# Modulation weights multiplied unsplit in fp32, in four column groups, through buffers of their own

**Profiler page.** How to read it: one execution, slowest core, us unless ns; L and a number is a source line. 1 busy time by engine, 2 the same in 40 slices (tenths; PEclk the granted TensorE clock), 3 DMA queues, 4 the chain that set the end, 5 groups by cost and what they waited for, 6 DMA issues and landing times.

```text
span 2309.6 us, 29146 instructions
## 1 busy us (share of the span) xinstructions
PE 2105.8 (91%) x11911; PEld 1764.5 (76%) x11911; DVE 1093.0 (47%) x1744; ACT 917.4 (40%) x1501; POOL 93.5 (4%) x169
## 2 busy tenths in 40 slices
PE   5999999999998898989999997898999777899989
PEld 4788999978885666768888865657999676688757
DVE  4335332434345674254443234445664596434653
ACT  4334232434342343253332124444553434533553
POOL 4100000000001000010000001000000100000000
PEclk9999999999998899989999997898999888778867
DMA  8433334335553242223333320403666542233201
GB/s 244 138 121 92 118 121 136 107 112 152 167 175 117 73 128 74 73 64 100 92 100 92 93 76 14 119 0 105 185 181 174 163 126 75 58 80 94 83 10 37
DMA packets 397220, 246.62 MB, mean 107 GB/s; under 512 B 28199, under 2 KB 393237, under 8 KB 397088
## 3 DMA queue, kind: packets, MB, share of 16 engines
q1 hardware_dynamic: 390672, 228.46, 33.8%
q0 software_dynamic: 6096, 16.11, 2.1%
q10 hardware_dynamic: 320, 0.20, 0.0%
HBM read 239.46 MB, written 5.24 MB: 106 GB/s over the span
## 4 chain that ended last, share of the span: by engine, by line
PE 82%; DVE 9%; ACT 4%; DMA 3%; issue 2%; POOL 0%; SPq 0%; DVEq 0%; ACTq 0%; POOLq 0%
PE bank L388 18%; PE bank L389 17%; PE bank L390 17%; PE bank L443 4%; PE bank L445 3%; PE bank L444 3%; PE bank L878 3%; DVE t L355 2%; DMA t<-in_ada_w 2%; DVE t L1785 2%; PE bank L1072 1%; PE bank L954 1%; PE bank L1932 1%; PE bank L560 1%; PE bank L2132 1%
## 5 line engine op out<-in xcount | busy, mean ns | idle before, releaser
L388 PE MATMUL bank<-t,t 128*128 128x512 f32 (+1 forms) x2308 | 819.2, 355 | 37.6 <-DVE t L611 23.4
L389 PE MATMUL bank<-t,t 128*128 128x512 f32 (+1 forms) x2308 | 798.6, 346 | 0.0
L390 PE MATMUL bank<-t,t 128*128 128x512 f32 (+1 forms) x2308 | 797.8, 346 | 0.0
L355 DVE TENSOR_TENSOR t<-t,t 128x1024 fp32r<-128x1024 f32 (+3 forms) x454 | 524.6, 1173 | 533.7 <-ACT t L346 533.6
L346 ACT ACTIVATE t<-t 128x1024 fp32r<-128x1024 f32 (+3 forms) x454 | 458.4, 1017 | 581.2 <-PE bank L390 389.1
L388 PEld LDWEIGHTS bank<-t,t 128*128 128x128 f32 x2308 | 451.4, 196 | 109.0 <-issue 45.4
L389 PEld LDWEIGHTS bank<-t,t 128*128 128x128 f32 x2308 | 453.5, 197 | 49.8 <-issue 2.9
L390 PEld LDWEIGHTS bank<-t,t 128*128 128x128 f32 x2308 | 452.5, 196 | 49.2
L443 PE MATMUL bank<-t,t 128*128 128x256 f32 (+1 forms) x672 | 196.5, 292 | 7.0 <-DVE t L698 3.6
L444 PE MATMUL bank<-t,t 128*128 128x256 f32 (+1 forms) x672 | 194.3, 289 | 0.0
L445 PE MATMUL bank<-t,t 128*128 128x256 f32 (+1 forms) x672 | 194.2, 289 | 0.0
(11 more groups left out here) (306 smaller groups left out, 1885.3 us busy)
## 6 DMA issues: line engine op xcount, KB each, us to landing
t<-in_ada_w SPq DMA_DIRECT2D x96, 512.0 KB, 4.9
t<-in_ffn_w_in SPq DMA_DIRECT2D x88, 512.0 KB, 3.8
t<-in_m_w_v SPq DMA_DIRECT2D x32, 512.0 KB, 3.3
t<-in_m_w_qk SPq DMA_DIRECT2D x32, 512.0 KB, 4.0
t<-in_ffn_w_out SPq DMA_DIRECT2D x32, 512.0 KB, 3.6
t<-in_e_w_in SPq DMA_DIRECT2D x28, 512.0 KB, 3.7
t<-in_o_w_in SPq DMA_DIRECT2D x18, 512.0 KB, 3.8
t<-in_m_w_og SPq DMA_DIRECT2D x16, 512.0 KB, 4.4
```

The source lines that it names most:

```text
L355: e.tensor_tensor(wlo[n % SPLIT][:, 0:m], raw[n % RAW][:, 0:m], whi[n % SPLIT][:, 0:m].bitcast(F32), ALU.subtract).then_inc(s["w_split"], 1)
L388: e.matmul(o, wh[:, k, :], hi(kk), start=kk == 0, stop=False, skip_group_check=True)
L389: e.matmul(o, wh[:, k, :], lo(kk), start=False, stop=False, skip_group_check=True)
L390: t = e.matmul(o, wl[:, k, :], hi(kk), start=False, stop=kk == K - 1, skip_group_check=True)
```

**Timings so far.**

| what | before |
|---|---|
| time, median of 3 runs | 2326.26 us (2316.6 to 2326.81) |
| profiled execution: its own time / its span | 2311.73 us / 2309.6 us |
| TensorE products (PE) busy | 2105.8 us, 91% of the span |
| TensorE weight loads (PEld) busy | 1764.5 us, 76% |
| VectorE / ScalarE / GpSimd busy | 1093.0 us / 917.4 us / 93.5 us |
| modulation products (L560, L561), sum of durations | 104.0 us + 100.3 us, 384 records each |
| chain that ended last, by engine | PE 82%, DVE 9%, ACT 4%, DMA 3% |
| DMA, mean over the span | 107 GB/s; 249 GB/s from 20 to 56 us |

**Task.**

```python
def _modulation(cond, w, b):
    m = jax.nn.silu(cond) @ w + b
    return jnp.split(m[:, None, :], 6, axis=-1)
...
def _modulate(x, shift, scale):
    return x * (1 + scale) + shift
...
    for i in range(DEPTH):
        ml = _modulation(c, ada_w[i], ada_b[i])
        mc = _modulation(c_ctx[None, :], ada_w[i], ada_b[i])
        hl = _modulate(x, ml[0], ml[1])
        hc = _modulate(xc, mc[0], mc[1])
        ...
        x = _layer_norm(ALPHA * x + ml[2] * yl, ln_g[i, 0], ln_b[i, 0])
        f = _conv_ffn(_modulate(x, ml[3], ml[4]), ffn_w_in[i], ffn_conv_w[i], ffn_conv_b[i], ffn_w_out[i])
        x = _layer_norm(ALPHA * x + ml[5] * f, ln_g[i, 1], ln_b[i, 1])
```

**Patch.** The modulation's weights are no longer split. A load is now 128 rows by 1024 columns (512 KB, one of 8 row blocks of one of 12 parts), and TensorE multiplies it in plain fp32: four products of 256 columns, each with a weight 32 columns wide (two condition vectors and zeros), each into another group of 32 PSUM partitions. The first 16 loads go through the raw buffers; the other 80 through GpSimd's queue into two buffers, taken from the split ring, which has three places instead of four until the end of the mixing. Loads are used behind the chunks: one behind each chunk of `og` and `up`, three behind each chunk of `v`, one and two in turn behind the chunks of `qk`; none in the mixing. A part's rows are copied and turned at once (two transposes of 128 x 128), and VectorE makes its 16 columns. The PSUM bank that held the turned values joins the seven others.

```diff
-        emptied = [ctx.enter_context(nc.semaphore(f"emptied{i}")) for i in range(7)]
+        ada_in = [ctx.enter_context(nc.semaphore(f"ada_in{i}")) for i in range(2)]
+        emptied = [ctx.enter_context(nc.semaphore(f"emptied{i}")) for i in range(8)]
...
-        ADA = pbank[7]
...
+        ada_raw = [T(RING + 4 * BLK * (RAW + SPLIT * i + SPLIT - 1), [P, BLK]) for i in (0, 1)]
-        bank, wts = Banks(7), Weights()
+        bank, wts = Banks(8), Weights()
...
-        def pe_ada(e, a):
-            l, m = divmod(a, 24)
-            key = ("ada", a)
-            ps = pe_open(e, key)
...
-            for k0 in (0, 4):
-                wh, wl = pe_block(e, key, I["ada_w"][l], k0, 4, ((256 * m, 256),))
-                for k in range(4):
-                    lhsT = STS[:, 4 * (k0 + k):4 * (k0 + k) + P]
-                    e.matmul(ps[:, 0:256], lhsT, wh[:, k, :], start=k0 + k == 0, stop=False, skip_group_check=True)
-                    t = e.matmul(ps[:, 0:256], lhsT, wl[:, k, :], start=False, stop=k0 + k == 7, skip_group_check=True)
-                t.then_inc(s["w_used"], 1)
-            bank.give(key)
-            if turned < a:
-                pe_ada_turn(e)
...
+        HOOKS = [1] * 32 + [3] * 8 + [1, 2] * 8 + [0] * 4
+        ada_at = [16 + sum(HOOKS[:h]) for h in range(len(HOOKS) + 1)]
...
+        def pe_ada(e, i):
+            part, k = divmod(i, 8)
+            l, p = divmod(part, 6)
+            if i < 16:
+                slot, landed = wts.add_plain(I["ada_w"][l], k, ((D * p, D),))
+                there, w = raw_in[slot], raw[slot]
+            else:
+                there, landed, w = ada_in[i % 2], 16 * (i // 2 - 7), ada_raw[i % 2]
...
+            ps = pe_open(e, ("rows", part)) if k == 0 else held(("rows", part))
+            e.wait_ge(there, landed)
+            for q in range(4):
+                t = e.matmul(ps[32 * q:32 * q + 32, 0:256], ST[:, k, :],
+                             w[:, 256 * q:256 * q + 256], start=k == 0, stop=k == 7, skip_group_check=True)
+            t.then_inc(s["ada_used"], 1)
...
+        def pe_ada_turn(e, part):
+            ps = pe_open(e, ("ada", part))
+            wait_emptied(e, ("rows", part))
+            for f in range(2):
+                t = e.transpose(ps[:, f * P:f * P + P], ROWS[:, f * P:f * P + P], ID)
...
+        def pool_ada(e, i):
+
+            part, k = divmod(i, 8)
+            l, p = divmod(part, 6)
+            if i >= 18:
+                e.wait_ge(s["ada_used"], i - 1)
+            e.dma_start(ada_raw[i % 2][:], I["ada_w"][l, k * P:k * P + P, D * p:D * p + D]).then_inc(ada_in[i % 2], 16)
+
+        def pe_hook(e, h):
+            for part in parts_done(h - 3):
+                pe_ada_turn(e, part)
+            for i in range(ada_at[h], ada_at[h + 1]):
+                pe_ada(e, i)
...
         def pool_og(e):
+            for i in range(16, 18):
+                pool_ada(e, i)
             for m in range(16):
+                pool_ada(e, 18 + m)
                 wait_emptied(e, ("og", m))
                 e.dma_start(gate_d[m], OST[:, m, :]).then_inc(s["gate_out"], 16)
...
         def pe_mlstm(e):
-            for a in range(32, 36):
-                pe_ada(e, a)
+            for h in range(56, 60):
+                pe_hook(e, h)
             pe_scores(e, 0)
...
                 if h:
                     pe_head_squares(e, h - 1)
-                for a in range(36 + 3 * h, 39 + 3 * h):
-                    pe_ada(e, a)
                 if h < 3:
                     pe_weighed(h + 1)
                 pe_mix(e, h)
```

More of the change, by code:

```diff
@@ L47 @@
 w_hi w_split w_used
-par_pe x_pe pads cond cond_hi cond_lo par_scaled wg_hi wg_lo
-ada_turned mod_made mod_lat mod_ctx mod_hi mod_lo
+par_pe x_pe pads cond par_scaled wg_hi wg_lo
+ada_used ada_turned mod_made mod_lat mod_ctx mod_hi mod_lo
 up_act up_silu xc_hi xc_lo
@@ L128, in __init__, with load @@
     def __init__(self):
-        self.blocks = []
+        self.blocks, self.plain, self.stream = [], [], []
+        self.slot, self.landed = [], []
+        self.part, self.free_after, self.owner = [], [], [0] * SPLIT
+        self.parts = SPLIT - 1
         self.span = {}
-        self.landed = []
         self.total = [0] * RAW
         self.hi = self.lo = 0
+    def load(self, entry, segs):
+        i = len(self.stream) % RAW
+        self.stream.append(entry)
+        self.total[i] += 16 * len(segs)
+        return i, self.total[i]
     def add(self, key, w, k0, nk, segs):
@@ L138, in add, with add_plain @@
         self.span.setdefault(key, []).append(n)
-        self.total[n % RAW] += 16 * len(segs)
-        self.landed.append(self.total[n % RAW])
-        return n
+        slot, landed = self.load((True, n), segs)
+        i = min(range(self.parts), key=lambda i: self.owner[i])
+        self.part.append(i)
+        self.free_after.append(self.owner[i])
+        self.owner[i] = n + 1
+        self.slot.append(slot)
+        self.landed.append(landed)
+        return n
+    def add_plain(self, w, k0, segs):
+        n = len(self.plain)
+        self.plain.append((w, k0, 1, segs))
+        return self.load((False, n), segs)
     def size(self, n):
@@ L232, in program @@
         MOD = T(CONST + 3584, [P, 2, 96])
-        ST = T(CONST + 4352, [P, 8, 2])
-        STS = T(AUX, [P, 160], F32R)
-        ROWS = [T(AUX + 640 + 1024 * i, [4, 256]) for i in range(2)]
+        ST = T(AUX, [P, 8, 32])
+        ROWS = T(AUX + 1024, [P, 256])
         WG = T(A3 + 16384, [P, 24, 16])
@@ L342, in split_hi @@
                 m = wts.size(n)
[L343 to L346, removed]
+                e.wait_ge(raw_in[wts.slot[n]], wts.landed[n])
+                if wts.free_after[n]:
+                    e.wait_ge(s["w_used"], wts.free_after[n])
+                elif wts.part[n] == SPLIT - 1:
+                    e.wait_ge(s["ada_used"], 96)
+                e.activation(whi[wts.part[n]][:, 0:m], raw[wts.slot[n]][:, 0:m], ACT.Copy).then_inc(s["w_hi"], 1)
         def split_lo(e, upto):
@@ L354, in split_lo @@
                 e.wait_ge(s["w_hi"], n + 1)
-                e.tensor_tensor(wlo[n % SPLIT][:, 0:m], raw[n % RAW][:, 0:m], whi[n % SPLIT][:, 0:m].bitcast(F32),
+                e.tensor_tensor(wlo[wts.part[n]][:, 0:m], raw[wts.slot[n]][:, 0:m], whi[wts.part[n]][:, 0:m].bitcast(F32),
                                 ALU.subtract).then_inc(s["w_split"], 1)
         def sp_weights(e):
-            for n, (w, k0, nk, segs) in enumerate(wts.blocks):
-                if n >= RAW:
-                    e.wait_ge(s["w_split"], n - RAW + 1)
+            for i, (split, n) in enumerate(wts.stream):
+                w, k0, nk, segs = (wts.blocks if split else wts.plain)[n]
+                if i >= RAW:
+                    before, m = wts.stream[i - RAW]
+                    if before:
+                        e.wait_ge(s["w_split"], m + 1)
+                    else:
+                        e.wait_ge(s["ada_used"], m + 1)
                 width = sum(c for _, c in segs)
-                dst = raw[n % RAW][:, 0:nk * width].rearrange("p (k m) -> p k m", k=nk)
+                dst = raw[i % RAW][:, 0:nk * width].rearrange("p (k m) -> p k m", k=nk)
                 o = 0
@@ L366, in sp_weights @@
                     e.dma_start(dst[:, :, o:o + c], w[k0 * P:(k0 + nk) * P, c0:c0 + c].rearrange("(k p) m -> p k m", p=P)
-                                ).then_inc(raw_in[n % RAW], 16)
+                                ).then_inc(raw_in[i % RAW], 16)
                     o += c
@@ L374, in pe_block @@
             e.wait_ge(s["w_split"], n + 1)
-            return [x[n % SPLIT][:, 0:nk * width].rearrange("p (k m) -> p k m", k=nk) for x in (whi, wlo)]
+            return [x[wts.part[n]][:, 0:nk * width].rearrange("p (k m) -> p k m", k=nk) for x in (whi, wlo)]
         def pe_fm(e, st, w, K, chunks, hi, lo, N, ready=None, after=None, beside=0):
@@ L485, in pool_loads @@
                 e.dma_start(XIN[:, i, :], I[seq][0, (i % 2) * P:(i % 2 + 1) * P, :]).then_inc(s["xin"], 16)
-            e.memset(STS[:, 32:160].bitcast(F32), 0.0).then_inc(s["pads"], 1)
+            e.memset(ST[:, :, 2:32], 0.0).then_inc(s["pads"], 1)
             e.memset(WG[:, 16:24, :], 0.0).then_inc(s["pads"], 1)
@@ L518, in dve_tokens @@
                 empties(e.tensor_copy(X[:, c, :], held(("x", c))[:]), ("x", c))
-        sts = STS[:, 0:32].rearrange("p (k f) -> p k f", f=4)
         def act_cond(e):
@@ L526, in act_cond @@
             t.then_inc(s["cond"], 1)
[L527 to L546, removed]
-            t.then_inc(s["ada_turned"], 1)
@@ L549, in pe_ada @@
-        def pe_ada(e, a):
-            l, m = divmod(a, 24)
-            key = ("ada", a)
-            ps = pe_open(e, key)
-            if a == 0:
-                e.wait_ge(s["cond_lo"], 1)
-                e.wait_ge(s["pads"], 1)
-            for k0 in (0, 4):
-                wh, wl = pe_block(e, key, I["ada_w"][l], k0, 4, ((256 * m, 256),))
-                for k in range(4):
```

(140 more changed lines are left out.)

**Predicted.** TensorE, busy 91% of the span, was taken to bound the kernel; units and gaps removed -95, loads +70, turns and shape changes +12, third-load waits +32, start -5 gave +14 us: 2338 us, range 2292 to 2415.

**Outcome.** Change in run time: -0.86%.

The changed kernel takes 2296.07 us (median of 5 runs, 2293.36 to 2302.52); the kernel before, measured beside it, 2318.6 us (5 runs, 2314.52 to 2326.81). The ratio is 0.9914, with a 95% interval of 0.989 to 0.9939: faster by 0.9%, 22.5 us between the medians.

A forecast was written before the change was run, and what follows sets the result against it.

The forecast's parts named there:

- The price of a load: Behind the start: column groups start in the previous group's second pass, so 0.88 us a load, 70 us for 80 loads.
- turns and changes of shape: On TensorE, around the added loads: turns and shape changes add an estimated 12 us.
- the strongest way to the other side: On TensorE: all four groups run at once, a load costs 0.44 us, 35 us less than counted, time 2305 us.
- The wait for the third load: In the values: the third load is sent for only when the first is used; 4 us idle, eight times, 32 us.
- The mixing: Between squares and mixing: without units, four gaps of 9 to 13 us end; 35 us counted, part returning as VectorE waits.
- Queries and keys: In the values, the queries and ahead of the mixing: 28 units of about 2.1 us leave, saving 59 us.
- The start: At the start, where loads bound the kernel: a gain of about 5 us.
- The sum: Whole kernel: -95 + 70 + 12 + 32 - 5 = +14 us, so 2338 us, slower.
- the rival's 2305 us: Whole kernel, if all four column groups run at once: a load costs 0.44 us, 35 us less than counted.
- 59 and 35: Savings: 59 us from 28 units in values, queries and ahead of the mixing, 35 us from gaps at the mixing; together 95.
- the groups one after the other: On TensorE: no overlap between column groups, 1.75 us a load, 140 us in all; kernel about 2420 us.

**Why the prediction was wrong.**

The main cause of the measured outcome: four fp32 products in four column groups of TensorE run at once, so the modulation's loads cost little enough to be spread over the earlier stages, and the mixing of values, which had waited for the modulation, is free of it. With the four products put into one column group, and widths, loads and order as they were, the kernel took 2392.05 us instead of 2296.07, ratio to before 1.031 instead of 0.991.

**The price of a load (the step that failed).** A load is four products, logged as eight records. The prediction took it as likeliest that each column group starts only in the second pass of the one before, 0.88 us a load, and with 12 us for turns and changes of shape 82 us for the 80 loads behind the start; from that it forecast 2338 us, slower. Measured, the eight records of a load take 0.57 us to the next start, 0.64 with the last one's end; in one group 1.91 us, three times as long. Where a stage's products stop for one load, the stop costs about 0.8 us, and each further load at the same stop 0.45 us more: 56 stops and 24 further loads make 56 us, with some 2 us for the turns 58, 24 less than forecast. That term alone turns the forecast from +14 to -10 us. The prediction had named this case as the strongest way to the other side, at 2305 us, and gave it too little weight. It had no row with two groups at work; the Trainium skill, TensorEngine Tiling (Array Packing), Key Properties, says that different tiles execute weight loads and products in parallel, and the trace agrees: 1.91 us against 0.64. The same section of the Trainium skill says that a change of tiling mode drains TensorE; the 0.2 us that a stop costs beyond its records fit that, though no run measures the change alone.

**The wait for the third load.** Three loads behind each chunk of the values from two buffers: forecast 4 us of idle eight times, 32 us. Measured 33.0 us, eight waits. So the wait was right, in mechanism and size. What was left out is what follows it: 15 to 20 products at the lower clock level, 0.21 us apart instead of 0.12, some 1.7 us each time, worked out from those distances. Seven of the eight times fall into the stage, so waits and clock cost it about 45 us. Its balance says the same: it grew by 41 us, though eight units of 2.2 us had left it and 24 loads of 13.6 us in all had come. With two loads at each stop instead of three the waits for loads are gone, the stage takes 206.5 us instead of 247.7, and the kernel 2263.43 us, ratio to before 0.976. In this stage the change cost more than it saved.

**The mixing.** Forecast 35 us for twelve units that stood with their splits and loads between a head's squares and its mixing. In the kernel before with only those twelve moved away to `up` the stretch from the end of `qk` to the output projection was 35.5 us shorter: right in size, though 26 of it are the units' own time on PE (2.2 us each) and only some 9 the splits and loads around them. In the changed kernel the stretch is 50.7 us shorter. Some 10 more are the five units behind the last chunk of `qk`, less the two loads that stand there now; the last 5 are within the noise, and no run tells apart what the eighth PSUM bank and the lighter splits add.

**Queries and keys.** Forecast 16 units of 2.1 us out and 24 loads in. The last unit and two loads count in the next stretch; by the measured prices, 2.2 us a unit, the others make the stage 18 us shorter, and it got 27 us shorter. The rest is not shown by a run. In the trace of before PE idles 5.0 us in the stage, where a split waited behind the gates' work on ScalarE and VectorE, and works some 9 us at the lower clock; in the changed kernel it is 0.0 and 3.4 us. Those differences are worth about 8 us, if work at the lower level takes twice as long.

**The start.** Forecast 5 us, measured 6.3.

**The sum.** Against the forecast of +14 us, loads give 24 back, waits and clock take 13 more, the mixing and the queries give some 17 back and the start 1: about -15. The profiled pair says -15 up to the output projection and -8.8 in all; the medians say -22.5, and the gap between these lies in the spread of single executions. The base had also moved, from 2326.26 to 2318.6 us with more runs. So it is partly luck that the rival's 2305 us lay so near: its sum counted 13 us too little for waits and clock and 17 us too little for the gains in the mixing and the queries, and the two nearly cancel. The prediction's arithmetic has small slips that decide nothing: 59 and 35 make 94, not 95; 2326 and 14 make 2340, not 2338; and with the groups one after the other its terms give 2410 us, not 2420. Measured, that case took 2392.05 us.

**What to carry to other kernels.**

A product with a narrow weight should stand in column groups of its own, several at a time: in fp32, too, four took TensorE a third of the time that they took in one group (0.64 us against 1.91). Small work that waits for transfers is cheap between long streams only if everything it needs is there when PE stops: with two buffers, two loads at a stop and not three, since each wait of 4 us here also halved the clock for the 15 to 20 products behind it. Before work is moved to another stage, look at which engine feeds it there: its price in products says nothing of a split that stands in the chain behind that stage's own work. Twelve split units of 2.2 us each, moved behind chunks of `up`, made that stage 77.7 us longer.

**What the runs had not been expected to show.**

Plain fp32 products in different column groups overlap through both logged passes: eight records between two starts 0.57 us apart, one product's worth being 0.44. The granted clock fell to its lower level behind every stop of the values, after 4.0 to 4.4 us of idle each, with streams of over 20 us at the higher level between them; the granted clock of the stage was 0.91 against 0.99 without those waits. And a modulation unit of the kernel before, 2.2 us behind a chunk of `qk`, cost 6.5 us behind a chunk of `up`.
